# Stage one of an 8-core RWKV/attention decoder step: packed tables, eight ring slots, other orders on TensorE and VectorE

### What is the reference?

```python
def rms_norm(x, g):
    y = xf * lax.rsqrt(jnp.mean(xf * xf, axis=-1, keepdims=True) + NORM_EPS)
    return (y * g.astype(jnp.float32)).astype(x.dtype)

def ada_params(c, w, b):                  # w: 1024 x 6144 per layer
    m = jax.nn.silu(c) @ w + b
    ...

def pre_norm(x, g, shift, scale):
    return rms_norm(x, g) * (1 + scale) + shift

# rwkv7_time_mix, on h = pre_norm(x, norm1_g[0], mp[0], mp[1])
    xr, xw, xk, xv, xa, xg = [h + xx * mix[i] for i in range(N_MIX_VEC)]
    w = -jax.nn.softplus(-(w0 + jnp.tanh(xw @ w1) @ w2)) - 0.5    # w1: 1024 x 64
    a = jax.nn.sigmoid(a0 + (xa @ a1) @ a2)                        # a1: 1024 x 64
    g = jax.nn.sigmoid(xg @ g1) @ g2                               # g1: 1024 x 128
```

### Which lines change?

The parameters come from one table `param_rows` made on the host, in one transfer instead of twelve, and the memset of the tile goes. The three first low-rank weights come from one table `lora_first`, already in the order of the tile, in one transfer instead of three. The ring of `ada_w` rows gets eight slots: rows 0 to 3 use the upper half, rows 4 to 7 the place of the x rows, two x blocks each, once these blocks were turned and squared. TensorE takes rows 4 to 7 after the second spread. VectorE puts `normal(0)` ahead of the mixing of the low-rank weights, `normal(1)` behind it, and takes one of the two subtractions that GpSimd had. `stay_awake` makes 20 matmuls in place of 10.

```diff
@@ -188,8 +188,8 @@
                 net.omix = mixed.enter_context(nc.sbuf_tensor("omix", [128, 48], F32))
                 net.sprevH, net.sprevL = (mixed.enter_context(nc.sbuf_tensor(f"sprev{n}", [128, DB, DEC], F32R)) for n in "HL")
                 with ExitStack() as under:
-                    net.xrow = under.enter_context(nc.sbuf_tensor("x_rows", [128, DB, D], F32))
-                    net.first_ring = under.enter_context(nc.sbuf_tensor("ada0_ring", [128, 4, Ada.GROUP], F32))
+                    net.first_ring = under.enter_context(nc.sbuf_tensor("x_rows", [128, DB, Ada.GROUP], F32))
+                    net.xrow = net.first_ring[:, 0:DB // 2].rearrange("p a (t d) -> p (a t) d", d=D)
                 net.XH, net.XL = (mixed.enter_context(nc.sbuf_tensor(f"hx{n}", [128, DB, 1 + TOK], F32R)) for n in "HL")
                 net.HH, net.HL = net.XH[:, :, 1:1 + TOK], net.XL[:, :, 1:1 + TOK]
                 net.s_late, net.s_lateG = (nc.alloc_semaphore(name=n) for n in ("late", "late_G"))
@@ -309,31 +309,31 @@
 
     GROUP = 2048
 
-    def __init__(self, net, ctx, tag, slots=4, strips=1, strip=None, ring=None, acc=None, accT=None):
+    def __init__(self, net, ctx, tag, slots=4, strips=1, strip=None, ring=None, acc=None, accT=None, first=0):
         nc = net.nc
-        self.net, self.slots = net, slots
+        self.net, self.slots, self.first = net, slots, first
         sem = lambda name: net.semaphore(f"{tag}_{name}")
         self.ring = ctx.enter_context(nc.sbuf_tensor(f"{tag}_ring", [128, slots, self.GROUP], F32)) if ring is None else ring
         self.strips = [ctx.enter_context(nc.sbuf_tensor(f"{tag}_strip{i}", [128, 512], F32))[:] for i in range(strips)] if strip is None else [strip]
         self.acc = ctx.enter_context(nc.psum_tensor(f"{tag}_acc", [128, 512], F32)) if acc is None else acc
         self.accT = ctx.enter_context(nc.psum_tensor(f"{tag}_accT", [128, 4, 128], F32)) if accT is None else accT
-        self.s_w = [sem(f"w{k}") for k in range(slots)]
+        self.s_w = [sem(f"w{k}") for k in range(4)]
         self.s_used, self.s_acc, self.s_strip, self.s_accT, self.s_mod = sem("used"), sem("acc"), sem("strip"), sem("accT"), sem("mod")
 
     def load_row(self, sp, g, k, layer, column):
 
-        sp.wait_ge(self.s_used, g * DB + k + 1)
+        sp.wait_ge(self.s_used, g * DB + k + 1 + self.slots - len(self.s_w))
         w = self.net.io["ada_w"][layer, k * 128:(k + 1) * 128, column:column + self.GROUP]
-        sp.dma_start(self.ring[:, k % self.slots, :], w).then_inc(self.s_w[k % self.slots], 16)
+        sp.dma_start(self.ring[:, (k + self.first) % self.slots, :], w).then_inc(self.s_w[k % len(self.s_w)], 16)
 
     def ready(self, pe, g):
         pe.wait_ge(self.s_strip, g + 1)
 
     def row(self, pe, g, k):
-        s = k % self.slots
-        pe.wait_ge(self.s_w[s], g * 16 * (DB // self.slots) + 16 * (k // self.slots + 1))
+        s, n = k % self.slots, len(self.s_w)
+        pe.wait_ge(self.s_w[k % n], g * 16 * (DB // n) + 16 * (k // n + 1))
         for q in range(4):
-            ins = pe.matmul(self.acc[32 * q:32 * q + 32, :], self.net.csil[:, k, :], self.ring[:, s, 512 * q:512 * q + 512], start=(k == 0), stop=(k == DB - 1), tile_position=(0, 32 * q), skip_group_check=True)
+            ins = pe.matmul(self.acc[32 * q:32 * q + 32, :], self.net.csil[:, k, :], self.ring[:, (s + self.first) % self.slots, 512 * q:512 * q + 512], start=(k == 0), stop=(k == DB - 1), tile_position=(0, 32 * q), skip_group_check=True)
         ins.then_inc(self.s_used, 1)
 
     def finish(self, pe, g):
@@ -428,7 +428,7 @@
         csil, xrow = net.csil, net.xrow
         tp = [ctx.enter_context(nc.psum_tensor(f"f_tp{i}", [128, DB, 128], F32)) for i in range(2)]
         wide = ctx.enter_context(nc.psum_tensor("f_wide", [128, NT, 512], F32))
-        ada = Ada(net, ctx, "ada0", ring=net.first_ring, accT=tp[0][:, 0:4, :])
+        ada = Ada(net, ctx, "ada0", slots=DB, ring=net.first_ring, accT=tp[0][:, 0:4, :], first=DB // 2)
         s_const, s_param, s_c, s_xs, s_shift, s_w = sem("const"), sem("param"), sem("c"), sem("xs"), sem("shift"), sem("w")
         s_x = [sem(f"x{t}") for t in range(DB)]
         s_zero, s_sig, s_sil, s_csil = sem("zero"), sem("sig"), sem("sil"), sem("csil")
@@ -454,18 +454,15 @@
             sp.dma_start(net.const[:], io["const_small"]).then_inc(s_const, 16)
             sp.dma_start(crow[0:1, :], io["c_prompt"]).then_inc(s_c, 16)
             sp.dma_start(crow[1:NV, :], io["c_sample"]).then_inc(s_c, 16)
-            sp.wait_ge(s_zero, 1)
-            for t, table in enumerate(PARAM_TABLES):
-                for name, n in table:
-                    at = PARAM_AT[name] - 128 * t
-                    ap = io[name]
-                    ap = ap.rearrange({1: "(r p) -> r p", 2: "a (r p) -> (a r) p", 3: "a b (r p) -> (a b r) p"}[len(ap.shape)], p=128) if name != "rw_rk" else ap.rearrange("a (b h) d -> (a b) (h d)", h=2)
-                    sp.dma_start(param_rows[at:at + n, t, :], ap).then_inc(s_param, 16)
+            sp.dma_start(param_rows[:], io["param_rows"].rearrange("(t p) x -> p t x", p=128)).then_inc(s_param, 16)
             for k in range(DB):
+                if k >= DB // 2:
+                    t = 2 * (k - DB // 2) + 1
+                    sp.wait_ge(s_tp, turn_of[t] + 1)
+                    sp.wait_ge(s_ss, t + 2)
                 ada.load_row(sp, 0, k, 0, 0)
                 if k == 3:
-                    for name, (at, n, _) in LORA_AT.items():
-                        sp.dma_start(cur[:, :, at:at + n], io[f"rw_{name}1"][0].rearrange("(k p) m -> p k m", p=128)).then_inc(s_w, 16)
+                    sp.dma_start(cur[:], io["lora_first"]).then_inc(s_w, 16)
             sp.wait_ge(s_ss, DB + 1)
             sp.dma_start(live, io["const_live"]).then_inc(s_mask, 16)
             sp.wait_ge(s_free, turn_of[DB - 1] + 1)
@@ -489,11 +486,8 @@
                     pool.wait_ge(s_hA, b // 2 + 1)
                 pool.tensor_tensor(hx[:, b, 1:1 + PAST], hx[:, b, 1:1 + PAST], live, ALU.mult).then_inc(s_live, 1)
 
-            for i, x in enumerate((prev, cur)):
-                pool.wait_ge(s_wh, i + 1)
-                if i:
-                    pool.wait_ge(s_wp, 4)
-                pool.tensor_tensor(net.lwL[:, 1 - i], x[:], net.lwH[:, 1 - i].bitcast(F32), ALU.subtract).then_inc(s_wl, 1)
+            pool.wait_ge(s_wh, 1)
+            pool.tensor_tensor(net.lwL[:, 1], prev[:], net.lwH[:, 1].bitcast(F32), ALU.subtract).then_inc(s_wl, 1)
             pool.wait_ge(s_mask, 16)
             for b in range(DB):
                 only_live(b)
@@ -507,7 +501,7 @@
                     if n - 2 in turn_of.values():
                         pe.wait_ge(s_freeA, turns[n - 2] + 1)
                 if what == "param":
-                    pe.wait_ge(s_param, 16 * sum(len(t) for t in PARAM_TABLES))
+                    pe.wait_ge(s_param, 16)
                     for t in range(3):
                         ins = pe.transpose(bank[:, t, :], param_rows[:, t, :], ident)
                     ins.then_inc(s_tp, 1)
@@ -551,16 +545,15 @@
                 if what == 5:
                     row(2)
                     spread(0)
-                if what in (6, 7):
-                    row(what - 3)
-            row(5)
+                if what == 6:
+                    row(3)
             spread(1)
-            row(6)
-            row(7)
+            for k in range(4, DB):
+                row(k)
             ada.finish(pe, 0)
             pe.wait_ge(s_free, len(turns))
             ada.turn(pe, 0)
-            stay_awake(net, pe, ada.acc[:, 0:128], 10)
+            stay_awake(net, pe, ada.acc[:, 0:128], 20)
             pe.wait_ge(s_freeA, DB)
             for k in range(DB):
                 if k in (5, 7):
@@ -591,7 +584,7 @@
             act.wait_ge(s_c, 32)
             act.activation(csig, crow, ACT.Sigmoid).then_inc(s_sig, 1)
             act.wait_ge(s_xs, 16)
-            act.wait_ge(s_zero, 3)
+            act.wait_ge(s_zero, 2)
             act.activation(junk[0:DEC], xsrow, ACT.Square, accum_out=ss[0:DEC, DB:DB + 1]).then_inc(s_ss, 1)
             for t in range(DB):
                 act.wait_ge(s_x[t], 16)
@@ -671,14 +664,13 @@
                 dve.wait_ge(s_hi, b + 1)
                 dve.tensor_tensor(net.HL[:, b, :], hx[:, b, 1:1 + TOK], net.HH[:, b, :].bitcast(F32), ALU.subtract).then_inc(s_lo, 1)
 
-            dve.memset(param_rows[:], 0.0).then_inc(s_zero, 1)
             dve.memset(ss[:], 0.0).then_inc(s_zero, 1)
             dve.memset(csil[:], 0.0).then_inc(s_zero, 1)
             dve.sem_inc(ada.s_strip, 1)
             dve.sem_inc(ada.s_mod, 1)
             dve.wait_ge(s_sig, 1)
             dve.tensor_tensor(crow, crow, csig, ALU.mult).then_inc(s_sil, 1)
-            dve.wait_ge(s_zero, 3)
+            dve.wait_ge(s_zero, 2)
             for what in ("c", "xs", "shift", 0):
                 freed(what)
             dve.wait_ge(s_sph, 1)
@@ -693,20 +685,21 @@
             mean(0)
```

(25 more changed lines are left out.)

### Where does the old version spend its time?

How to read it: one execution, slowest core, us unless ns; L and a number is a source line. 1 busy time by engine, 2 the same in 40 slices (tenths; PEclk the granted TensorE clock), 3 DMA queues, 4 the chain that set the end, 5 groups by cost and what they waited for, 6 DMA issues and landing times.

```text
span 1119.4 us, 24104 instructions; the slowest of 8 cores (1106.0 to 1119.4 us)
## 1 busy us (share of the span) xinstructions
PE 982.1 (88%) x10166; PEld 886.4 (79%) x10166; DVE 627.3 (56%) x1113; ACT 471.4 (42%) x825; POOL 122.7 (11%) x119
## 2 busy tenths in 40 slices
PE   4479899998999977878887789999999998899996
PEld 3267598988899967866567688898888997799996
DVE  3564839788749974236446877565555636221223
ACT  5246967668322333333333446353535434320001
POOL 0351213112122220100002400000000000000000
PEclk9788999999999987999999898999898999988998
DMA  9841688999694998299987388758597423367873
GB/s 291 261 164 71 229 271 218 247 239 257 164 276 110 261 250 230 76 283 309 335 243 250 108 275 279 277 197 300 193 337 261 152 76 114 111 211 263 279 267 114
DMA packets 166328, 247.51 MB, mean 221 GB/s; under 512 B 76128, under 2 KB 125972, under 8 KB 158414
## 3 DMA queue, kind: packets, MB, share of 16 engines
q1 hardware_dynamic: 152476, 196.40, 56.4%
q10 hardware_dynamic: 9250, 27.84, 8.3%
q0 software_dynamic: 4496, 21.74, 5.8%
HBM read 199.80 MB, written 46.40 MB: 220 GB/s over the span
## 4 chain that ended last, share of the span: by engine, by line
PE 44%; DVE 6%; ACT 3%; issue 2%; DMA 1%; POOL 0%; DVEq 0%; ACTq 0%
PE t_acc L2630 14%; PE t_acc L2612 7%; PE t_acc L2613 7%; PE t_acc L2614 7%; PE c_pU L2045 2%; PE c_pG L2045 2%; PE t_aux L336 2%; PE c_pD L2045 2%; DMA c_panels<-in_ada_w 1%; PE c_pA L2045 1%; DVE c_W L2307 1%; ACT c_W L2202 1%; DVE c_S L2292 1%; DVE t_wL L2497 1%; DVE t_rs L2962 0%
## 5 line engine op out<-in xcount | busy, mean ns | idle before, releaser
L1434 PE MATMUL kvr_acc<-hxH,kvr_wH 128*128 128x344 f32 x312 | 103.0, 330 | 4.8 <-ACT kvr_work L1485 2.6
L2490 ACT ACTIVATE t_wH<-c_panels 128x1024 fp32r<-128x1024 f32 x76 | 79.8, 1050 | 52.9 <-PE t_acc L2614 52.9
L1436 PE MATMUL kvr_acc<-hxH,kvr_wL 128*128 128x344 f32 x312 | 99.8, 320 | 0.0
L1435 PE MATMUL kvr_acc<-hxL,kvr_wH 128*128 128x344 f32 x312 | 99.7, 320 | 0.0
L2612 PE MATMUL t_acc<-t_AL,t_wH 128*128 128x258 f32 x320 | 93.1, 291 | 4.1 <-DVE t_AL L2904 2.9
L2497 DVE TENSOR_TENSOR t_wL<-c_panels,t_wH 128x1024 fp32r<-128x1024 f32 x76 | 93.4, 1230 | 0.9 <-ACT t_wH L2490 0.9
L2614 PE MATMUL t_acc<-t_AH,t_wL 128*128 128x258 f32 x320 | 91.7, 286 | 0.0
L2613 PE MATMUL t_acc<-t_AH,t_wH 128*128 128x258 f32 x320 | 91.4, 286 | 0.0
L2612 PE MATMUL t_acc<-t_HL,t_wH 128*128 128x258 f32 x288 | 85.5, 297 | 2.3 <-DVE t_HL L2988 2.3
L2613 PE MATMUL t_acc<-t_HH,t_wH 128*128 128x258 f32 x288 | 84.4, 293 | 0.0
L2614 PE MATMUL t_acc<-t_HH,t_wL 128*128 128x258 f32 x288 | 84.2, 293 | 0.0
(11 more groups left out here) (461 smaller groups left out, 2304.3 us busy)
## 6 DMA issues: line engine op xcount, KB each, us to landing
c_panels<-in_tail_panels SPq DMA_DIRECT2D x78, 1024.0 KB, 6.2
t_ada_ring<-in_ada_w SPq DMA_DIRECT2D x24, 1024.0 KB, 8.7
c_panels<-in_ada_w ACTq DMA_DIRECT2D x16, 1024.0 KB, 12.1
ada_ring<-in_ada_w SPq DMA_DIRECT2D x8, 1024.0 KB, 16.5
scr_BK<-kvr_work SPq DMA_DIRECT2D x32, 256.0 KB, 5.4
hx_saved<-hx SPq DMA_DIRECT2D x8, 516.5 KB, 3.1
kvrb_hx<-hx_saved ACTq DMA_DIRECT2D x8, 516.5 KB, 6.1
scr_A<-lora_oa POOLq DMA_DIRECT2D x8, 516.0 KB, 3.2
```

Of the source, the lines that this page charges most:

```text
L1434: pe.matmul(out, wH[:, s, b, :], net.HH[:, b, t], start=(b == 0), stop=False)
L1435: pe.matmul(out, wH[:, s, b, :], net.HL[:, b, t], start=False, stop=False)
L1436: ins = pe.matmul(out, wL[:, s, b, :], net.HH[:, b, t], start=False, stop=(b == DB - 1))
L2490: act.activation(wH[:, t], ring[:, r, u % 2], ACT.Copy).then_inc(s_whi, 1)
```

### What were the times without the change?

| what | before |
|---|---|
| time, median of 3 runs | 1120.9 us (1117.53 to 1122.57) |
| the profiled execution's own time | 1121.29 us |
| its span on the slowest core | 1119.4 us |
| spans of the 8 cores | 1106.0 to 1119.4 us |
| TensorE busy in the span | 982.1 us (88%) |
| VectorE, ScalarE, GpSimd busy | 627.3, 471.4, 122.7 us |
| mean granted TensorE clock on the slowest core | 0.939 |
| DMA moved | 247.51 MB, mean 221 GB/s |
| first `affine` on ScalarE | starts at 61.71 us |
| first low-rank matmul | starts at 68.13 us |

### Faster or slower?

Run time stayed within half a per cent, up by 0.44%.

The changed kernel took 1124.02 us (median of 20 runs) against 1120.86 us before (20 runs). The ratio is 1.0044, with a 95% interval from 1.0025 to 1.0064: slower by 0.44%, which is 4.9 us (2.8 to 7.2); the plain medians differ by 3.2 us. The forecast was 1112 us, faster.

The account below looks back on a forecast made before the run. Stage one, ending at 61.71 us, was taken to be bound by VectorE's chain and the ada_w rows through TensorE. An affine 8.5 us earlier plus fillers, about 9 us off 1120.9, gave 1112 us, range 1106.5 to 1118.

Parts of the forecast that it names:

- passed that gain on whole: After stage one: all that follows hangs on the first affine, so its 8.5 us gain reaches the kernel's total undiminished.
- free of its last turn at 35 us or a little earlier: Stage one, VectorE: its last copy of x ends by 35 us, then 17 us of work end at about 52 us.
- Its own case for the other side: Stage one ends later than before, by 3 us with the extra matmuls and subtraction: 1124 us; chance of slower 0.05.
- row 7 waits for the last turn: First cause in the slower case: ada_w row 7 waits for the last turn, delaying stage one; no size of its own.
- rows and x slow each other: Second cause in the slower case: transfers of ada_w rows and x slow each other in stage one; no size of its own.
- GpSimd's subtraction blocks VectorE's: Third cause in the slower case: GpSimd's subtraction holds up VectorE's in stage one; no size of its own.
- The size of the gain: End of stage one: the first affine starts near 53 us instead of 61.71 us, put at 8.5 us earlier.
- its 9.27 us of waiting for the low-rank weights: Stage one, VectorE: idle 9.27 us before mixing; the norm's first half, 4.4 us, was to move into this idle time.
- the sum of VectorE's work: Stage one, behind VectorE's last turn: norm halves, mixing, diagonal, subtraction and small steps were to take 17 us together.
- the rows: Stage one, TensorE's chain: 14.3 MB landed by 46 us at some 330 GB/s, modulation out of PSUM at 50 to 52 us.
- 1 us from the ten more filler matmuls: TensorE before the low-rank products: ten more matmuls fit in 6 us of idle time, may save about 1 us of slow clock.

### Why was the prediction wrong?

The forecast was 1112 us, 9 us faster; the kernel measured 4.9 us slower (ratio 1.0044, 1.0025 to 1.0064). Its sum had stage one end, at the first affine, at 53 us instead of 61.71 us, and passed that gain on whole.

**What failed: the step that VectorE is "free of its last turn at 35 us or a little earlier".** It took the arrival of x from the kernel before and did not ask what the earlier transfers would do to it. The main cause of the measured outcome is that the packed parameter table takes eleven issues from SyncE, so that the first four 1 MB rows of `ada_w` are issued from 2.3 us instead of 7.8 us (pages' cores). They share the DMA engines with x: its last block lands at 41.3 us instead of 30.1, the last turn on TensorE starts at 41.4 us instead of 34.8, and the 19 us from there to the first affine end at 60.5 us instead of the 57.6 us of before (medians of eight cores). Of the 4.9 us this makes the 2.9 us of stage one; without it the affine came at the time that was forecast. With the parameters' twelve transfers put back alone (and the input tensors that they read), all else as changed, the last block landed at 30.1 us again, the affine came at 53.8 us, and the kernel stood at 0.9970 of before (0.9936 to 1.0004). With both tables kept and only the rows held until x's first block was in, the affine came at 55.0 us, so the time of issue makes 5.5 of these 6.7 us; the other 1.2 us were not tried by themselves. The early rows cost only together with the other parts of the change: with the parameter table alone in the kernel before, the last block landed at 33.8 us and the affine came at 57.0 us, no later than before. The changed kernel runs its DMA engines fuller than before (348 GB/s instead of 182 between 30 and 40 us), but with the wrong transfers first. The Trainium skill, page "DMA: Bandwidth & Descriptors", section "Queues, rings and completion order", says that each DMA engine goes round robin between the queues for which it has work, packet by packet. By that, x on ScalarE's queue gets only a share of the engines while SyncE's queue holds the rows; the trace agrees, with x block 3 in at 22.7 us instead of 13.4.

**The forecast had named this, and gave it too little.** Its own case for the other side was a stage one that ends later than before and 1124 us in all, with a chance of 0.05 for slower: row 7 waits for the last turn, rows and x slow each other, GpSimd's subtraction blocks VectorE's. The total came out at that figure, partly by luck. Of its three causes the second was at work, as above. The other two bound nothing: the last row, issued behind the last turn, had landed when TensorE came to it, and VectorE's subtraction took 2.29 us, starting as GpSimd's of 4.73 us ended. And a good part of the 4.9 us comes from a later stage that it did not name.

**The size of the gain was read from one core.** The page's core ended stage one at 61.71 us, the median of its eight cores at 57.6 us; its 9.27 us of waiting for the low-rank weights was 4.51 us on another. Had x been in time, the affine at 53.8 us would have brought 3.8 us and not 8.5. With the parameters' transfers put back the kernel gained 0.3%, 3.3 us, by its middle value; the interval, 0.9936 to 1.0004, just includes no gain.

**What held: the sum of VectorE's work.** The forecast had 17 us behind the last copy; on the page's core the same instructions took 16.7 us, from 44.07 to 60.78 us. The diagonal came down from 4.99 to 0.83 us, the subtraction of 2048 columns cost 2.29 us (2.2 forecast), each half of the norm 4.42 us. With the former order on VectorE and GpSimd put back the affine came at 59.3 us instead of 60.5, behind a last turn that was as much earlier, and the kernel at 1.0043: the new order neither caused the loss nor gained anything while x was late.

**What failed without deciding: the rows.** The last row was forecast at 46 us (its 14.3 MB at 330 GB/s from 2 us on come to 45.3) and landed at 50.7; the modulation was to be out of PSUM by 50 to 52 us and was out at 57.9 us in the median, because TensorE takes the last four rows behind the second spread, and that hangs on the last turn. VectorE came to it at 59.9 us, so this chain ended second, but only by 2 us. With the parameters' transfers put back it ended at 51.5 us.

**What failed: 1 us from the ten more filler matmuls.** The first three low-rank products took 1.20 us in both kernels, at the slower of the clock's two levels: the granted clock was 0.50 from 66 to 70 us before and 0.52 from 65 to 70 us after (at 1.00 three such took 0.72 us). With 10 fillers the kernel took 1.0028 of before (1.0008 to 1.0047) and not more than with 20 (1.0038, 1.0009 to 1.0066).

**What the sum did not have: a later stage, 3.7 us.** The key, value and receptance stage, unchanged in code, took 317.2 and 318.1 us before and twice 321.8 us after; the kernels with single parts put back or put in lay between 319.1 and 325.3. By the records, the lower granted clock cost it 14.5 us before and 17.2 us after (means of two traces, the lost share of each stretch summed), and TensorE was idle in it for 26.6 and 29.1 us; the two overlap. The medians of stage one give 2.9 us and this stage 3.7; together they are more than the 4.9 us measured and lie within its interval, 2.8 to 7.2. Neither putting the input tensors back in their former places (325.3 us) nor a shorter instruction stream on TensorE (321.4 us with 10 fillers) took the loss away. Its cause is open. The cores start the stage closer together in the changed kernel (standard deviation 1.5 and 1.6 us, against 3.0 and 2.0 before), but over ten traces this goes with the stage's length only loosely (correlation -0.6), and it was not tried by itself.

So the forecast went wrong by 6.7 us at the arrival of x, by 4.7 us at the single core, and by 3.7 us at a stage whose loss has no shown cause.

### What carries over to other kernels?

When a change makes issuing cheaper, ask which transfers now start earlier and whose bytes they delay. Here twelve small transfers had been giving x a head start that the program does not spell out; a wait of SyncE on x's first block keeps most of it (affine at 55.0 instead of 60.5 us). A head start can also be too long: with the rows held until all of x was in, TensorE's program order put the last turn behind row 3 and the affine came at 57.8 us. And read a stage's end on all cores before a gain is taken from one of them.

### What did the runs show of the hardware that had not been expected?

- Transfers issued by two engines hold each other back: x (8 blocks of 512 KB) took until 41.3 us to land beside 1 MB rows issued from 2.3 us and until 30.1 us with rows issued at about 8 us, and was in at 20.8 us when the rows were held until then.
- What stands ahead of the rows on SyncE's queue counted beside the time of issue: with the rows issued from 8.6 us behind twelve small transfers the last block of x landed at 30.1 us, and with the rows issued from 7.8 us behind a bare wait at 35.9 us (medians). Why was not tried.
- The same eight issues of x do not always take ScalarE the same time: 5.0 us in the median before and 6.9 us in the changed kernel (5.07 and 8.70 us on the pages' cores), and all that ScalarE does next moves with them: its first table load came at 10.42 instead of 6.81 us there, and the first copy of c, which waits for the sigmoid, at 15.26 instead of 11.66 us. The early rows are not the whole of it: with them held until x was in it was still 6.0 us, and with the twelve parameter transfers back 5.3 us.
- Two traces of the same unchanged stage differed by under 1 us before (318.1 and 317.2) and not at all after (321.8), while kernels with edits elsewhere had it 1.5 to 7.7 us above the mean of before.
